# First projection of a two-layer decoder step: pairs of output tiles by Strassen's seven products

### Which function is being tuned?

```python
def short_conv_layer(x, conv_state, g, w_in, conv_w, w_out):
    h = rmsnorm(x, g)
    b_gate, c_gate, xin, z = jnp.split(h @ w_in, 4, axis=-1)
    u = c_gate * xin
    u_pad = jnp.concatenate([conv_state.astype(u.dtype), u], axis=1)
    T = u.shape[1]
    conv = conv_w[0] * u_pad[:, 0:T]
    for j in range(1, CONV_W):
        conv = conv + conv_w[j] * u_pad[:, j:j + T]
    y = b_gate * conv * jax.nn.silu(z)
    return x + y @ w_out, u_pad[:, -(CONV_W - 1):]
```

### Which lines change?

Two consecutive tiles (c_gate with xin, or z with b_gate) form a pair. Its weights are taken as four quarters (two tiles by two halves of the 1024 channels), and the stream of the first two blocks, now of 360 tokens each, as four quarters too (two halves of channels by two blocks). Seven products of quarters, of 12 matmuls each, take the place of eight; the third block, of 368 tokens, keeps its 24 matmuls for each tile. 13 of the 16 pairs go this way: the two of the first layer step and the last one of the eighth do not. Four sums of weight quarters for each pair and four sums of stream quarters, once, are formed and split on VectorE and ScalarE, and VectorE adds the products up, in `fast_pair`. The sums need room: the stream is put back together in the first layer step and written to DRAM, its rows and those of the first four gated results come back in the eighth step, before `w_out`.

Buffers, and transfers:

```diff
-BLK = [(0, 364), (364, 728), (728, TT)]
+BN = 360
+BLK = [(0, BN), (BN, 2 * BN), (2 * BN, TT)]
+HK = KC // 2
...
+        s3 = ExitStack()
+        T3raw = sb(s3, "T3_raw", [P, HK, BN])
+        s3.close()
+        T3lo = sb(sl, "T3_lo", [P, HK, BN], F32R)
+        kept01 = sb(sl, "kept", [P, 2, BN])
...
+        sw = ExitStack()
+        WShi = sb(sw, "wsum_hi", [P, 4, HK, P], F32R)
+        s4 = ExitStack()
+        WSraw = sb(s4, "wsum_raw", [P, 4, HK, P])
+        s4.close()
+        WSlo = sb(sw, "wsum_lo", [P, 4, HK, P], F32R)
...
+        Thi = sb(sw, "T_hi", [P, 3, HK, BN], F32R)
+        Tlo = sb(sw, "T_lo", [P, 3, HK, BN], F32R)
...
+        T3hi = sb(sa, "T3_hi", [P, HK, BN], F32R)
+        kept2 = sb(sa, "kept_third", [P, BN])
...
-            def conv_loads(j, first, last):
+            def conv_loads(j, first, last, early):
...
                     if t and not (first and t == 1):
                         load_a1(j, t)
+                    if t == 3 and first:
+                        sp.wait_ge(sems["x_kept"], KC)
+                        for k in range(KC):
+                            sp.dma_start(d["x"][k], X[:, k, :]).then_inc(sems["x_parked"], 16)
+                    if t == 3 and early:
+                        sp.wait_ge(sems["dve_evac"], START["dve_evac"] + 9 * j)
+                        sp.sem_inc(sems["step"], 1)
+                        yj = Y[:, bass.ds(j + 3, 1), :].rearrange("p a n -> p (a n)")
+                        sp.dma_start(d["y"][bass.ds(j - 1, 1)].rearrange("a p n -> (a p) n"), yj[:, 0:SEQ]).then_inc(sems["y_away"], 16)
+                        sp.dma_start(d["rest"][:, 0, bass.ds(NS * j - NS, NS)], yj[:, SEQ:]).then_inc(sems["y_away"], 16)
                     if t == 3 and not last:
                         load_a1(j, 0, 1)
...
+            conv_layers(sp, conv_loads, 5)
+            sp.wait_ge(sems["block_done"], START["block_done"] + 12 * KC - 6)
+            sp.wait_ge(sems["y_away"], 32 * 4)
+            for k in range(4):
+                sp.dma_start(Y[:, k, 0:SEQ], d["y"][k]).then_inc(sems["y_back"], 16)
+                sp.dma_start(Y[:, k, SEQ:], d["rest"][:, 0, NS * k:NS * k + NS]).then_inc(sems["y_back"], 16)
+            for k in range(KC):
+                sp.dma_start(X[:, k, :], d["x"][k]).then_inc(sems["x_back"], 16)
```

GpSimd and TensorE:

```diff
+                if first:
+                    g.wait_ge(sems["x_lo"], 9)
+                    g.wait_ge(sems["x_root"], 1)
+                    g.wait_ge(sems["x_sq"], 4)
+                    for k in range(HK, KC):
+                        g.tensor_tensor(X[:, k, :], f(Hhi[:, k, :]), f(Hlo[:, k, :]), ALU.add).then_inc(sems["x_kept"], 1)
                 gain(1, G_A, loaded(3, 4, j))
...
-                g.tensor_tensor(at_pair(X, j).rearrange("p a n -> p (a n)"), f(at_pair(Hhi, j)).rearrange("p a n -> p (a n)"),
-                                f(at_pair(Hlo, j)).rearrange("p a n -> p (a n)"), ALU.add).then_inc(sems["x_kept"], 1)
...
+            def fast_pair(j, p):
...
+                q = 2 * j - 2 + p
+                done = lambda n: pe.wait_ge(sems["dve_evac"], START["dve_evac"] + 9 * j + n)
+                def part(bank, wh, wl, hh, hl, signal=None):
+                    out = PS[:, bank, 0:BN]
+                    for k in range(HK):
+                        mm(out, wh[:, k, :], hh[:, k, :], start=(k == 0), stop=False)
+                        mm(out, wh[:, k, :], hl[:, k, :], start=False, stop=False)
+                        end = mm(out, wl[:, k, :], hh[:, k, :], start=False, stop=(k == HK - 1))
+                    if signal is not None:
+                        end.then_inc(sems[signal], 1)
+                def plain(par, bank):
+                    s, e = BLK[2]
+                    out = PS[:, bank, 0:e - s]
+                    for k in range(KC):
+                        mm(out, whi[:, par, k, :], Hhi[:, k, s:e], start=(k == 0), stop=False)
+                        mm(out, whi[:, par, k, :], Hlo[:, k, s:e], start=False, stop=False)
+                        end = mm(out, wlo[:, par, k, :], Hhi[:, k, s:e], start=False, stop=(k == KC - 1))
+                    end.then_inc(sems["block_done"], 1)
+                u, v = slice(0, HK), slice(HK, KC)
+                (s0_, e0_), (s1_, e1_) = BLK[0:2]
+                pe.wait_ge(sems["w_split"], START["w_split"] + 4 * j + 2 * p + 1)
+                done((-1, 2)[p])
+                part(3, whi[:, 0, u, :], wlo[:, 0, u, :], Hhi[:, u, s0_:e0_], Hlo[:, u, s0_:e0_], "q_part")
+                pe.wait_ge(sems["sum_split"], 4 * q + 5)
+                part(1, WShi[:, 0], WSlo[:, 0], Thi[:, 0], Tlo[:, 0])
+                pe.wait_ge(sems["sum_split"], 4 * q + 6)
+                part(4, WShi[:, 1], WSlo[:, 1], Thi[:, 1], Tlo[:, 1], "q_part")
+                part(0, whi[:, 0, v, :], wlo[:, 0, v, :], Hhi[:, v, s0_:e0_], Hlo[:, v, s0_:e0_], "block_done")
+                pe.wait_ge(sems["sum_split"], 4 * q + 7)
+                part(6, WShi[:, 2], WSlo[:, 2], T3hi, T3lo, "block_done")
+                pe.wait_ge(sems["sum_split"], 4 * q + 8)
+                part(7, WShi[:, 3], WSlo[:, 3], Hhi[:, v, s1_:e1_], Hlo[:, v, s1_:e1_], "block_done")
+                done((0, 2)[p])
+                plain(0, 2)
+                pe.wait_ge(sems["w_split"], START["w_split"] + 4 * j + 2 * p + 2)
+                pe.wait_ge(sems["q_kept"], q + 1)
+                part(3, whi[:, 1, v, :], wlo[:, 1, v, :], Thi[:, 2], Tlo[:, 2], "block_done")
+                done((0, 3)[p])
+                plain(1, 5)
```

ScalarE:

```diff
+            def sums_hi(count):
+                act.wait_ge(sems["sum_raw"], count)
+                for x in range(4):
+                    af(WShi[:, x], WSraw[:, x], ACT.Copy).then_inc(sems["sum_hi"], 1)
+            def stream_sums_hi():
+                act.wait_ge(sems["sum_raw"], 1)
+                act.wait_ge(sems["x_parked"], 16 * KC)
+                for x in range(4):
+                    af(Thi[:, x] if x < 3 else T3hi[:, :, :], T_raw[x] if x < 3 else T3raw[:, :, :], ACT.Copy).then_inc(sems["sum_hi"], 1)
...
+            def fast_pair(j, p, sums):
+                q, done = 2 * j - 2 + p, 12 * j + 6 * p
+                act.drain()
+                w_hi(1, done, gained=4 * j + 2 * p + 2)
+                act.wait_ge(sems["q_part"], 2 * q + 1)
+                af(kept[0], PS[:, 3, 0:BN], ACT.Copy).then_inc(sems["q_kept"], 1)
+                if p == 1:
+                    silu(j, 0)
+                    silu(j, 1)
+                if sums:
+                    sums_hi(q + 3)
+                act.drain()
+                w_hi(0, done + 4, gained=4 * j + 2 * p + 3)
+                if p == 1:
+                    silu(j, 2)
...
+                    if first and t == 3:
+                        stream_sums_hi()
+                        sums_hi(2)
```

VectorE; the bodies of `gated` and `convolve` are those of before, and `split_lo` and what follows is unchanged but for the wait for the stream's return:

```diff
+            def stream_kept():
+                for k in range(HK):
+                    tt_(X[:, k, :], f(Hhi[:, k, :]), f(Hlo[:, k, :]), ALU.add).then_inc(sems["x_kept"], 1)
+                ve.drain()
...
+            def stream_sums():
+                ve.wait_ge(sems["x_kept"], KC)
+                (s0_, e0_), (s1_, e1_) = BLK[0:2]
+                up, low = X[:, 0:HK, :], X[:, HK:KC, :]
+                tt_(T_raw[0], up[:, :, s1_:e1_], up[:, :, s0_:e0_], ALU.subtract)
+                tt_(T3raw[:, :, :], low[:, :, s1_:e1_], up[:, :, s1_:e1_], ALU.subtract)
+                ve.drain()
+                tt_(T_raw[1], low[:, :, s1_:e1_], T_raw[0], ALU.subtract)
+                ve.drain()
+                tt_(T_raw[2], low[:, :, s0_:e0_], T_raw[1], ALU.subtract)
+                ve.drain().then_inc(sems["sum_raw"], 1)
...
+            def stream_sums_lo():
+                for x in range(4):
+                    ve.wait_ge(sems["sum_hi"], x + 1)
+                    if x < 3:
+                        tt_(Tlo[:, x], T_raw[x], f(Thi[:, x]), ALU.subtract).then_inc(sems["sum_split"], 1)
+                    else:
+                        tt_(T3lo[:, :, :], T3raw[:, :, :], f(T3hi[:, :, :]), ALU.subtract).then_inc(sems["sum_split"], 1)
+                ve.drain()
...
+            def weight_sums(n):
+                a11, a12, a21, a22 = (raw[:, x, c:c + HK, :] for x in range(2) for c in (0, HK))
+                w = [WSraw[:, x] for x in range(4)]
+                ve.wait_ge(sems["w_gained"], n + 2)
+                tt_(w[0], a21, a22, ALU.add)
+                tt_(w[2], a11, a21, ALU.subtract)
+                ve.drain()
+                tt_(w[1], w[0], a11, ALU.subtract)
+                ve.drain()
+                tt_(w[3], a12, w[1], ALU.subtract)
+                ve.drain().then_inc(sems["sum_raw"], 1)
+            def weight_sums_lo(q):
+                for x in range(4):
+                    ve.wait_ge(sems["sum_hi"], 4 * q + 5 + x)
+                    tt_(WSlo[:, x], WSraw[:, x], f(WShi[:, x]), ALU.subtract).then_inc(sems["sum_split"], 1)
...
+            def fast_pair(j, p, yj, sums, early):
+                q, done = 2 * j - 2 + p, 12 * j + 6 * p
```

(165 more changed lines are left out.)

104 lines of the change are left out of this document (46 added, 58 removed).

### Where does the old version spend its time?

One profiled execution on the slowest core, in us unless ns is written; L12 is line 12 of the kernel. 1 busy time (PEld: TensorE's weight loads), 2 busy tenths in 40 slices (PEclk: granted clock), 3 DMA queues, 4 the chain that ended last, 5 costly groups with the idle time before them and its releaser, 6 DMA issues.

```text
span 1769.3 us, 32967 instructions
## 1 busy us (share of the span) xinstructions
PE 1687.0 (95%) x11747; PEld 1592.6 (90%) x11747; DVE 908.9 (51%) x1433; ACT 673.1 (38%) x1103; POOL 351.2 (20%) x304
## 2 busy tenths in 40 slices
PE   7999999999999998999999999999878999799997
PEld 6999999999999997999999999999856776799997
DVE  5444443345253377656666665666645455425443
ACT  4111111113142253565556566555533333304322
POOL 2434444330000010222232222222120000000111
PEclk9999999999999998999999999999969999899998
DMA  4111111111211132221211112111238997721102
GB/s 154 49 50 37 49 37 49 49 49 48 64 45 45 30 138 48 68 62 37 61 38 49 37 58 64 37 55 32 90 132 317 372 394 285 251 76 45 45 15 102
DMA packets 164181, 161.89 MB, mean 92 GB/s; under 512 B 18796, under 2 KB 140780, under 8 KB 163990
## 3 DMA queue, kind: packets, MB, share of 16 engines
q1 hardware_dynamic: 164108, 161.02, 27.6%
q10 hardware_dynamic: 10, 0.02, 0.0%
HBM read 137.21 MB, written 23.80 MB: 91 GB/s over the span
## 4 chain that ended last, share of the span: by engine, by line
PE 85%; DVE 5%; issue 3%; ACT 2%; SPq 1%; DMA 1%; POOL 1%; DVEq 1%; POOLq 0%; ACTq 0%
PE PS L657 14%; PE PS L659 14%; PE PS L658 14%; PE PS L837 7%; PE PS L839 6%; PE PS L838 6%; PE PS L897 4%; PE PS L885 4%; PE PS L948 3%; PE PS L868 2%; PE PS L1009 2%; PE PS L869 2%; PE PS L967 2%; PE PS L852 1%; PE PS L993 1%
## 5 line engine op out<-in xcount | busy, mean ns | idle before, releaser
L657 PE MATMUL PS<-Hhi,w_hi 128*128 128x364 f32 (+1 forms) x1584 | 522.5, 330 | 4.7 <-issue 3.7
L659 PE MATMUL PS<-Hhi,w_lo 128*128 128x364 f32 (+1 forms) x1584 | 521.2, 329 | 0.0
L658 PE MATMUL PS<-Hlo,w_hi 128*128 128x364 f32 (+1 forms) x1584 | 520.5, 329 | 0.0
L657 PEld LDWEIGHTS PS<-Hhi,w_hi 128*128 128x128 f32 x1584 | 298.4, 188 | 6.0 <-issue 3.9
L658 PEld LDWEIGHTS PS<-Hlo,w_hi 128*128 128x128 f32 x1584 | 298.8, 189 | 0.0
L659 PEld LDWEIGHTS PS<-Hhi,w_lo 128*128 128x128 f32 x1584 | 298.7, 189 | 0.0
L837 PE MATMUL PS<-Hhi,w_hi 128*128 128x364 f32 x720 | 249.2, 346 | 3.5 <-DVE w_lo L1426 3.5
L566 POOL TENSOR_TENSOR w_raw<-w_raw,GT 128x1024 f32<-128x1024 f32 x65 | 126.3, 1944 | 620.3 <-DMA w_raw<-in_w_kv 398.3
L839 PE MATMUL PS<-Hhi,w_lo 128*128 128x364 f32 x720 | 236.9, 329 | 0.0
L838 PE MATMUL PS<-Hlo,w_hi 128*128 128x364 f32 x720 | 236.6, 329 | 0.0
L1092 ACT ACTIVATE w_hi<-w_raw 128x1024 fp32r<-128x1024 f32 (+1 forms) x97 | 105.9, 1092 | 290.6 <-PE PS L659 272.0
(11 more groups left out here) (248 smaller groups left out, 2329.0 us busy)
## 6 DMA issues: line engine op xcount, KB each, us to landing
Kpages<-in_cache_k SPq DMA_DIRECT2D x64, 512.0 KB, 5.8
Vpages<-in_cache_v SPq DMA_DIRECT2D x64, 512.0 KB, 5.7
w_raw<-in_w_in_a SPq DMA_DIRECT2D x64, 256.0 KB, 3.1
w_raw<-in_w_ple_gate SPq DMA_DIRECT2D x16, 512.0 KB, 3.9
w_raw<-in_w_kv SPq DMA_DIRECT2D x32, 256.0 KB, 3.2
w_raw<-in_w_in_b SPq DMA_DIRECT2D x32, 256.0 KB, 3.1
parked_x<-X SPq DMA_DIRECT2D x8, 544.0 KB, 6.0
X<-parked_x SPq DMA_DIRECT2D x8, 544.0 KB, 7.6
```

The lines of the kernel that those rows point to most:

```text
L657: mm(out, wh, hi[:, k, s:e], start=(k == 0), stop=False)
L658: mm(out, wh, lo[:, k, s:e], start=False, stop=False)
L659: last = mm(out, wl, hi[:, k, s:e], start=False, stop=(k == nk - 1))
```

### How long did it take before?

| | before |
|---|---|
| median of 3 runs | 1773.2 us (1772.81 to 1778.13) |
| profiled execution | 1771.19 us, span 1769.3 us |
| TensorE matmul, busy share of the span | 95% (11747 matmuls) |
| VectorE / ScalarE / GpSimd busy | 51% / 38% / 20% |
| chain that ended last | 85% TensorE, 5% VectorE |
| granted TensorE clock, mean | 0.977 |

### Faster or slower?

New time over old: 1.0259, so slower.

The kernel after takes 1819.08 us (median of 4 runs, 1818.29 to 1822.9), the one before 1773.99 us beside it: a ratio of 1.0259, 95% interval 1.0243 to 1.0275. It is slower by 45 us.

The account below looks back on a forecast made before the run. The prediction took TensorE to bound the kernel where the change acts. It summed -26 us of matmuls, +38 of stalls and +11 of preparation to +23 us, 1796 us, with a range of 1768 to 1822 us.

Parts of the forecast that it names:

- The saving: On TensorE in the projection: 12 of 144 matmuls fewer in each of 13 pairs, about 2.0 us a pair, 26 us in all.
- The stalls: At pairs of tiles, in VectorE's chain that frees TensorE's bank: 2 us in first pairs, 4 in second, 38 us in all.
- The preparation: Ahead of the first pair: recombining rows and four stream sums come before the second tile's scales, about 11 us.
- the collision: In the pairs: VectorE's SBUF operations stand still while GpSimd works, estimated as 2 us of stall in first pairs, 4 in second.
- strongest way to a faster kernel: Engines rarely collide, preparation hides behind tiles one and two, about 12 us of stalls remain: 1759 us; chance of faster 0.17.

### Why the direction was right and the size was not

**The main cause.** The forecast was 23 us more (26 saved, 38 of stalls, 11 of preparation); 45 were measured. The change makes VectorE's chain the bound of the projection. TensorE's part of a pair of tiles fell from 23.9 to 21.96 us; VectorE, which now forms and splits sums of weights and adds products up, needs 25.3 to 26.8 us in the second pairs (z, b_gate), where the convolution and two gates lie too. TensorE then stands still at the next start, until the second block is evacuated. With the weight sums left out the waits went and the kernel took 1776 us instead of 1819 us, 41 us less by the ratios to before. The sum of the stage, up to the first sum with `w_out`: -25.3 us for 13 pairs (13 times 1.945), +31.5 us of waits at 12 starts, +12.2 us of half clock, +22.4 us by which the first pair starts late, and +3.1 us at the end: +43.9, of 46.2 that the trace shows in this stage. The remaining 2.3 us are not placed.

**The saving, forecast as 26 us, was right.** It was worked out from the distance of recurring evacuations; without sums a layer step took 43.92 us where it took 47.81 before.

**The stalls, forecast as 38 us, came to 31.5 us; the agreement is partly luck.** The forecast took the time in which VectorE stands still beside GpSimd, 2 us in a first pair (c_gate, xin) and 4 in a second one, one for one as time that TensorE loses. VectorE does lose that time: by its durations against the shortest of the same shape 3.0 us in first pairs (four splits take 4.08 us beside GpSimd's multiplications and 2.50 without) and 2.3 to 3.9 us in second ones (the convolution's first line takes 2.46 us beside GpSimd's gains and 0.92 without). But it doesn't come out one for one. With the multiplications left out the kernel took 1820 us, no less than with them, with the sums left out of first pairs alone 1818 us, and with the sums' splits put behind the second tile's evacuation 1811 us. In the first two the 14.6 us of waits at second pairs' starts were gone; about half of them came back at the first pairs' starts (24.4 and 25.9 us instead of 16.9), and the rest was lost as half clock behind these (18.8 and 19.3 us instead of 12.2). In a first pair VectorE has time in which it waits for TensorE's products (7.3 us in the step from 204 us on); in a second pair it works nearly without a pause, and its end sets the next start. The forecast had seen that the second pair is the longer (4 against 2 us of stall), and missed that the two waits hang together: measured, they were 2.8 and 2.4 us. What GpSimd's gains in the second pairs cost by themselves, and what the time won in first pairs would be worth with the clock kept up, no run shows.

**Two steps failed about equally. The preparation, put at 11 us, cost 22.4.** The forecast counted only the delay of the scales that the second tile's evacuation needs. That was 12.5 us of waits. A part of it is the collision that the forecast used elsewhere and did not look for here. VectorE's nine small scalings before, and after, when GpSimd put the stream together from 35.87 to 46.1 us:

```profile
36.55 1.85 DVE L1458 TENSOR_SCALAR Y<-ident,rt 128x128 f32<-128x128 f32 x9
```

```profile
36.26 12.56 DVE L1610 TENSOR_SCALAR Y<-ident,rt 128x128 f32<-128x128 f32 x9
```

```profile
35.87 10.23 POOL L628 TENSOR_TENSOR X<-Hhi,Hlo 128x1088 f32<-128x1088 f32 x4 [1.60 <-ACT rt L1233]
```

With the additions moved behind the scales, eight of the scalings took 1.65 us in all; beside them, each of the first four took 2.3 to 2.6 us, the length of one addition. (The Trainium skill, page "SBUF — State Buffer", section "Who interferes with whom", calls the port pair of the two engines an exclusive lock under which the later one blocks for the whole instruction; the 12.56 us agree.) The forecast left out what comes behind: rounding and splitting four stream sums of 1440 elements, the first weight sums and a tile's split stand ahead of the last evacuation, and the first pair waited another 7.2 us; half clock at these restarts took some 3 us more. With this work moved behind the scales the waits only changed their place (1821 us): by the trace the parking of the stream, 4.4 MB, was then issued 9 us later and held back the next weight tile, which SyncE issues behind it. A kernel in which that tile goes first was not tried.

**The other failed step is a term that was not in the sum: the clock, 12.2 us.** In seven of the 13 starts the granted clock falls to 1.2 GHz behind the wait, for some 3 us in six of them and some 7 at the first pair, partly within its wait. With the waits at the other 12 starts filled by matmuls that nobody reads, the clock stayed up there and the kernel took 1812 us, 5.5 us less by the ratios to before, whose intervals overlap by a little. The loss fell by 8.2 us (12.2 to 4.0), so not all of it held the chain.

**A second one that was not in it: the return.** The weights of `w_out` are queued behind the stream and the gated rows that come back, 6.5 MB; ScalarE waited 9.14 us for them, and the stage loses 3.1 us between the last pair and the first sum. This was read from the trace, not tried by itself. So the stage's 46.2 us are 23.2 above the forecast: 11.4 from the preparation, 12.2 from the clock, 3.1 from the return, 0.7 from the saving and 2.3 not placed, less 6.5 from the stalls.

**The other side.** The forecast's strongest way to a faster kernel had the preparation hidden and 12 us of stalls. Neither came about: the first step lost 22.4 us, and even with no stalls at pairs the kernel was at 1776 us, no faster than before.

### What carries over to other kernels?

A scheme that takes a twelfth of the matmuls away pays only if the engines that form its sums and add its products up still fit in the shorter time; compare their unbroken work in the fullest period with TensorE's, not their mean share (VectorE was busy for 75% of the pair stage, and yet TensorE waited for it at every start). Work taken out of the pairs that had room gained nothing here: half of the wait came back at the next start, the rest went to the clock. So ask which period has no pause, and look at the clock before a null result is put down to one cause. Price the preparation by the chain that runs through it, its transfers included, and allow for a loss of clock behind a wait of TensorE.

### What did the runs show of the hardware?

Waits of equal length had different consequences. After a wait of 2.44 us that ended at 126.2 us the granted clock stayed at 2.4 GHz, after one of 2.44 us that ended at 178.3 us it was at 1.2 GHz for about 3 us (windows: TensorE busy and matmuls, clock, DMA):

```profile
126.18 0.44 PE L808 MATMUL PS<-Hhi,w_hi 128*128 128x360 f32 x1 [2.44 <-DVE scrU L1693]
```

```profile
127.00:128.00 1.00, 1.00 (x8) 1.00 0.71 197
```

```profile
178.31 0.44 PE L808 MATMUL PS<-Hhi,w_hi 128*128 128x360 f32 x1 [2.44 <-DVE scrU L1693]
```

```profile
180.00:181.00 1.00, 1.00 (x5) 0.50 0.07 7
```

Dummy matmuls through the waits at the 12 starts, and nothing else changed, kept it up. So the price of a wait on TensorE was between 1 and 1.7 times its length at these starts of the kernel after, and which one it is could not be read from the wait. In the two kernels with waits of 3.9 to 4.4 us at all six first pairs' starts, without GpSimd's multiplications or without the first pairs' sums, the clock fell behind every one of the 12.
